# Sample attention in a hybrid decoder step: keys and values in ring slots of their own, the output gate's projections inside the loop

## Chip, cores and metric

The kernel runs on one core of one Trainium2 chip. The metric is the device time of one execution in microseconds, the median over runs. TensorE is called PE here, VectorE DVE, ScalarE ACT; SP is the engine that issues nearly all transfers.

## What is computed

One decoder layer for a prompt of 256 tokens and a group of 8 sample sequences of one token each (264 token columns in all, `NT`), all in float32. Cut to what matters here:

```
h    = RMSNorm(x) * (1 + scale1) + shift1
proj = h @ w_in        # q | k,v x3 | branch gates | DeltaNet q,k,v | a | b | out gate z | merge gates
# sample group, per sequence: three attentions with their own gates
o = g0 * attend(compressed keys/values) + g1 * attend(selected blocks of the paged cache) + g2 * attend(window)
# DeltaNet branch
o_dn = RMSNorm(gated_delta(q, k, v, a, b)) * silu(z)
x += gate1 * W_out(sigmoid(G_a) * (o @ w_br_a) + sigmoid(G_d) * (o_dn @ w_br_b))
x += gate2 * PEER(...)
```

The sample group's selected keys and values come from a paged cache through a page table: 8 pages of 128 rows for each of the 8 sequences. A row of a page holds both KV heads' keys (256 floats) and then both heads' values (256 floats). The window state `win` has, for each sequence, 128 partitions by 2048 floats: keys in the first half, values in the second. The output gate z is 8 tiles of 128 output columns (tiles `T_Z` to `T_Z`+7), needed only later, by the DeltaNet branch.

## The kernel before

**The ring.** All large operands pass through four slots of 2 MB in SBUF (`ring`, `SLOTS` = 4, 16 KB in each partition). SP issues the loads in program order. A load of use n of slot s waits for the counter `slot_used[s]` to reach n + 1, and counts `slot_full[s]` up, or `cache_full[s]` for cache pages and windows. PE (or DVE) counts `slot_used[s]` up once it has read the slot. A weight slot of `w_in` holds two tiles. `PAGED[s]` says how many uses of a slot are counted in `cache_full` and not in `slot_full`.

**Around the change the program goes as follows.** After the main projections come norms and rotations, then the compressed keys (PE L613 and L614, `cmp_done`). Then DVE and ACT work through the DeltaNet convolution (DVE L1646 and L1648 with ACT's Silu L1195, last L1198), while PE projects the output gate: `project` for slots 0 to 3 (the matmuls are L554: 32 of them for a slot, 128 for the four), each tile evacuated from PSUM by ACT (`evacuate`, L1142 and L1144). The evacuations stand behind the convolution in ACT's program. PE then transposes the prompt's values and the compressed values (L625 to L633). ACT copies these out (L1204 to L1209, `vt_evac`), and the 16 units of prompt attention start (L646 and on).

**Sample attention** is a loop over q = 0..3 written out, two sequences in each iteration. In an iteration:

1. PE waits for the pages and the window and computes scores (L704 compressed, L706 selected, L707 window) into PSUM banks 0 to 3.
2. DVE copies them to `SS` (L1713 to L1715) and signals `r_cmpmax` (L1717). ACT exponentiates the compressed part (L1242), DVE normalizes it and signals `r_imp`, PE sums the importance over heads (L711), DVE masks one block, takes maxima (L1727 to L1736), ACT exponentiates (L1246), DVE normalizes (L1738 to L1742, `r_norm`).
3. PE transposes the 13 tiles of probabilities (L716), ACT copies them out (L1250 to L1254, `r_evac`), PE multiplies by the values (L729, 104 matmuls, `bank[0]`), ACT copies the result (L1256), PE turns it (L738), ACT stores it (L1260, `r_out`).

For an iteration SP loads three slots of 2 MB: one sequence's eight pages (256 KB each, keys and values together; L312 is the read of the page number, L313 the transfer), the other's eight pages, and the windows of both (L360). These twelve items go round the four slots, so item n takes slot n mod 4. In the next iteration the first item is loaded one slot ahead; its second and third wait for slots that this iteration's value matmuls set free, the first of them half way through the values (after j == 1). Each page costs SP a read of the page number from `ptab` into a register and then a transfer.

After the loop ACT goes on with the decay rows (L1266 and on) and the head sums (PE L593).

Of the kernel before, what the change touches and what calls it, by code (L numbers as in the profile page):

```python
# [26 lines left out]
P = 128  # L27
D = 2048
KT = D // P
SEQ = 256  # L30
NS = 8
NT = SEQ + NS
# [27 lines left out]
PAGED = (3, 3, 3, 11)  # L60
# [52 lines left out]
def build_program(nc, I, O):  # L113
    with ExitStack() as ctx:
# [175 lines left out]
        slc_slot = [ring[:, s, :].rearrange("p (a v n) -> p a v n", a=PAGES, v=2) for s in range(SLOTS)]  # L290
# [4 lines left out]
        def _(sp):  # L295
# [12 lines left out]

            def load_pages(s, use, seq, name, dst):
                sp.wait_ge(slot_used[s], use + 1)  # L310
                for p in range(PAGES):
                    page = sp.value_load(ptab[0:1, bass.ds(seq * PAGES + p, 1)], min_val=0, max_val=POOL - 1)  # L312
                    sp.dma_start(dst(p), I[name][bass.ds(page, 1)].rearrange("a p (v n) -> p (a v) n", v=4)  # L313
                                 if name == "cache_cmp" else I[name][bass.ds(page, 1)].rearrange("a p n -> p (a n)")
                                 ).then_inc(cache_full[s], 16)
# [19 lines left out]
            for s in range(SLOTS):  # L335
                load(s, 15, I["w_in"][T_Z // 2 + s])
# [189 lines left out]
        def _(pe):  # L526
# [159 lines left out]

            pe.wait_ge(S["qpad_done"], 1)
            for q in range(4):
                items = [3 * q, 3 * q + 1, 3 * q + 2]
                slots = [n % 4 for n in items]  # L690
# [4 lines left out]
                for n in items:  # L695
                    before = [m for m in range(n + 1) if m % 4 == n % 4]
                    done = 16 * sum(1 if m % 3 == 2 else PAGES for m in before)
                    pe.wait_ge(cache_full[n % 4], done + (16 * PAGES * 8 if n % 4 == 3 else 0))
                wslot = ring[:, slots[2], :].rearrange("p (b n) -> p b n", b=2)
                for j in range(4):  # L700
# [4 lines left out]
                    for m in range(2):  # L705
                        pe.matmul(bank[1 + m][r, :], qs, slc_slot[slots[b]][:, 4 * m:4 * m + 4, 0, g * P:(g + 1) * P], **kw)  # L706
                    mm = pe.matmul(bank[3][r, :], qs, wslot[:, b, g * WIN:(g + 1) * WIN], **kw)  # L707
# [9 lines left out]
                mm.then_inc(S["r_turned"], 1)  # L717
                pe.wait_ge(S["r_evac"], q + 1)
                for j in range(4):
                    b, g, r = j // G, j % G, slice(32 * j, 32 * j + 32)  # L720
                    for a in range(13):
                        n = NC0 if a == 4 else P
                        if a < 4:
                            v = wslot[:, b, G * WIN + a * 256 + g * P:G * WIN + a * 256 + (g + 1) * P]
# [6 lines left out]
                    if j == 1:  # L731
                        mm.then_inc(slot_used[slots[0]], 1)
# [1527 lines left out]
```

## Time and profile before

| | |
|---|---|
| median of 3 runs | 3313.51 us (3309.18 to 3320.33) |
| the profiled execution | 3319.12 us |
| its span in the trace | 3317.3 us |
| PE busy | 2925.8 us (88%) |
| DVE busy | 1695.2 us (51%) |
| ACT busy | 965.3 us (29%) |
| mean granted TensorE clock | 0.926 of full |

Busy shares are averages over stages with different limits. The profile's chain of waits follows the work that ended last back from the end: at each step to what released it. Times in it are from the start of the span. A matmul of float32 appears in the trace as two matmul instructions, so a count of x64 is 32 matmuls of the program.

### The profile page before, as it was taken

The page shows a single profiled execution, that of the slowest core. Times are in us where ns is not written, and L with a number is a line of the kernel's source. Part 1 is how long each engine was busy: PE and PEld are TensorE (multiplying, and loading weights), DVE is VectorE, ACT ScalarE, POOL GpSimd, SP SyncE. Part 2 cuts the span into 40 slices and gives each one's busy share as a digit, 9 for nine tenths or more (in the row PEclk, how much of TensorE's full clock was granted, in tenths as well). Part 3 has the DMA queues.
Part 4 walks back from the last instruction along what each step waited for, and adds up shares of the span by engine and source line. Part 5 has one row for each costly group of instructions (what it writes and reads, how often), then busy time and mean ns, then how long its engine had stood idle before and what let it go on. Part 6 is the DMA issues. An engine that isn't in the chain of part 4 may idle for free.

```text
span 3317.3 us, 42568 instructions
## 1 busy us (share of the span) xinstructions
PE 2925.8 (88%) x16456; PEld 2463.2 (74%) x16456; DVE 1695.2 (51%) x2731; ACT 965.3 (29%) x1257; POOL 18.6 (1%) x21
## 2 busy tenths in 40 slices
PE   5799895684467879989889999999999999999999
PEld 2577773563256848879888888888887888888887
DVE  0154425551253150046535987777674666666665
ACT  1000001241121111123331135554443444444443
POOL 0000000000000000000000000000000000000000
PEclk8899997796678779989999999999999999999999
DMA  9565676113312036665433445566697788887885
GB/s 399 219 228 208 231 292 208 56 47 102 147 76 83 32 149 256 253 278 194 164 129 145 172 171 222 217 229 221 263 391 288 253 293 284 295 288 283 291 284 184
DMA packets 182494, 707.03 MB, mean 213 GB/s; under 512 B 20854, under 2 KB 119798, under 8 KB 144758
## 3 DMA queue, kind: packets, MB, share of 16 engines
q1 hardware_dynamic: 170726, 671.94, 54.7%
q10 hardware_dynamic: 9360, 16.85, 1.3%
q0 software_dynamic: 2304, 16.78, 1.3%
q8 instruction: 75, 1.23, 0.2%
q14 instruction: 29, 0.24, 0.0%
HBM read 662.81 MB, written 51.09 MB: 215 GB/s over the span
## 4 chain that ended last, share of the span: by engine, by line
PE 79%; DVE 10%; DMA 6%; SPq 2%; issue 2%; ACT 2%; DVEq 0%; ACTq 0%
PE psum L554 13%; PE psum L1039 12%; PE psum L1088 7%; PE psum L1090 7%; PE psum L1089 7%; PE psum L1040 6%; PE psum L998 5%; PE psum L914 3%; PE psum L915 3%; PE psum L916 3%; DMA ring<-in_w_ada 3%; PE psum L534 2%; PE psum L1019 2%; DMA ring<-in_w_in 1%; DVE xT L1572 1%
## 5 line engine op out<-in xcount | busy, mean ns | idle before, releaser
L554 PE MATMUL psum<-hT,ring 128*128 128x264 f32 x2560 | 602.4, 398 | 70.5 <-DMA ring<-in_w_in 33.6
L1995 DVE TENSOR_TENSOR w_lo<-ring,w_hi 128x1024 fp32r<-128x1024 f32 x464 | 545.0, 1219 | 196.5 <-ACT w_hi L1449 196.5
L554 PEld LDWEIGHTS psum<-hT,ring 128*128 128x128 f32 x2560 | 499.2, 196 | 168.8 <-issue 69.1
L1039 PE MATMUL psum<-h_both,w_hi 128*128 128x512 f32 x1664 | 593.1, 399 | 1.2 <-DVE h_both L2011 1.2
L1040 PE MATMUL psum<-h_both,w_lo 128*128 128x256 f32 x1664 | 466.0, 280 | 0.0
L1449 ACT ACTIVATE w_hi<-ring 128x1024 fp32r<-128x1024 f32 x464 | 451.9, 1045 | 32.8 <-ACT CK L1436 25.6
L1088 PE MATMUL psum<-w_hi,acts 128*128 128x512 f32 x1024 | 398.6, 389 | 0.5 <-DVE acts L2047 0.5
L1090 PE MATMUL psum<-w_hi,acts 128*128 128x512 f32 x1024 | 398.4, 389 | 0.0
L1089 PE MATMUL psum<-w_lo,acts 128*128 128x512 f32 x1024 | 398.4, 389 | 0.0
L1039 PEld LDWEIGHTS psum<-h_both,w_hi 128*128 128x128 f32 x1664 | 312.7, 188 | 79.4 <-issue 7.9
L1040 PEld LDWEIGHTS psum<-h_both,w_lo 128*128 128x128 f32 x1664 | 313.1, 188 | 0.0
L1540 DVE TENSOR_TENSOR adaT<-psum,params 128x18 f32 x48 | 8.5, 176 | 546.5 <-PE psum L543 546.5
L1088 PEld LDWEIGHTS psum<-w_hi,acts 128*128 128x128 f32 x1024 | 192.2, 188 | 40.4 <-DVE acts L2047 0.9
L1090 PEld LDWEIGHTS psum<-w_hi,acts 128*128 128x128 f32 x1024 | 192.2, 188 | 40.1
L1089 PEld LDWEIGHTS psum<-w_lo,acts 128*128 128x128 f32 x1024 | 192.2, 188 | 39.9
L1490 ACT ACTIVATE acts<-arena 128x1024 fp32r<-128x1024 f32 x64 | 67.9, 1061 | 368.6 <-DVE arena L2042 364.1
L998 PE MATMUL psum<-hT,ring 128*128 128x256 f32 x768 | 168.3, 382 | 2.7 <-ACT arena L1399 2.0
L998 PEld LDWEIGHTS psum<-hT,ring 128*128 128x128 f32 x768 | 146.8, 192 | 23.3 <-ACT arena L1399 2.2
L534 PE MATMUL psum<-ring,cstat 128*32 128x256 f32 x1536 | 108.4, 430 | 44.0 <-DMA ring<-in_w_ada 42.5
L1897 DVE TENSOR_TENSOR w_lo<-ring,wd_hi 128x1024 fp32r<-128x1024 f32 x96 | 111.0, 1218 | 52.1 <-ACT wd_hi L1363 52.1
L2003 DVE TENSOR_REDUCE CK<-psum 128x512 f32<-128x1024 f32 x52 | 63.7, 1224 | 143.1 <-PE psum L1040 143.1
L2042 DVE TENSOR_TENSOR arena<-arena 128x1024 f32<-128x1024 f32 x64 | 78.3, 1224 | 106.3 <-DMA arena<-route_w 106.2
(413 smaller groups left out, 3584.5 us busy)
## 6 DMA issues: line engine op xcount, KB each, us to landing
ring<-in_w_peer_u SPq DMA_DIRECT2D x64, 2048.0 KB, 8.7
ring<-in_w_peer_v SPq DMA_DIRECT2D x64, 2048.0 KB, 7.9
ring<-in_w_ada SPq DMA_DIRECT2D x48, 2048.0 KB, 12.2
ring<-in_w_in SPq DMA_DIRECT2D x42, 2048.0 KB, 8.0
arena<-gelu_scratch SPq DMA_DIRECT2D x64, 512.0 KB, 8.6
arena<-route_w SPq DMA_DIRECT2D x64, 512.0 KB, 9.4
ring<-in_cache_cmp SPq DMA_DIRECT2D x64, 256.0 KB, 3.4
ring<-in_cache_slc SPq DMA_DIRECT2D x64, 256.0 KB, 3.0
```

Of the source, the lines that this page charges most:

```text
L534: mm = pe.matmul(bank[4 + s % 2][g:g + 32, 0:256], cstat[:, k, :], w[:, k, :], start=(k < 4), stop=(k >= KT - 4), tile_position=(0, g))
L554: mm = pe.matmul(bank[b + j][:, 0:NT], w[:, k, j * P:(j + 1) * P], hT[:, k, :], start=(k == 0), stop=(k == KT - 1))
L914: pe.matmul(out, w_top, x_top, start=start, stop=False)
L998: mm = pe.matmul(bank[b + j][:, 0:SEQ], slot_kt(s)[:, k, j * P:(j + 1) * P], hT[:, k, 0:SEQ], start=(k == 0), stop=(k == KT - 1))
L1039: pe.matmul(out, top[:, k, c], h2_both[:, :, k, 0:SEQ], start=k == 0, stop=False)
L1040: mm = pe.matmul(out[:, SEQ:2 * SEQ], rest[:, k, c], h2_hi[:, k, 0:SEQ], start=False, stop=k == KT - 1)
L1088: pe.matmul(out, x[:, 0, j, tok], top[:, j, cols], start=begin, stop=False)
L1089: pe.matmul(out, x[:, 0, j, tok], rest[:, j, cols], start=False, stop=False)
L1090: mm = pe.matmul(out, x[:, 1, j, tok], top[:, j, cols], start=False, stop=end)
L1449: act.activation(w_hi[:, s % 2, cols], ring[:, s, cols], ACT.Copy).then_inc(S["expert_hi"], 1)
L1897: dve.tensor_tensor(w_lo[:, q % 4, r], ring[:, q % 4, r], dense_hi(q % 2, c), ALU.subtract).then_inc(S["split_lo"], 1)
L1995: dve.tensor_tensor(w_lo[:, s, cols], ring[:, s, cols], w_hi[:, s % 2, cols], ALU.subtract).then_inc(S["expert_lo"], 1)
```

## The change

The four slots get fixed parts in sample attention. Slot 0 holds the selected keys of both sequences of an iteration, slot 1 their values, slot 2 the window keys in its first half and the window values in its second, and slot 3 the output gate's weights, one slot's worth (2 tiles) per iteration. So a page is now fetched in two transfers of 128 KB, keys and values apart: 32 page transfers per iteration in place of 16. The window is fetched in two transfers of 1 MB. The projections of z leave their place ahead of the prompt attention. Their 32 matmuls for a slot are spread over the iteration by `z_part` (banks 2 and 3): 6 ahead of the importance sum, 18 ahead of the transposes, 4 ahead of the value matmuls, 4 behind them. ACT evacuates the two tiles at the end of each iteration.

```diff
-PAGED = (3, 3, 3, 11)
+PAGED = (4, 4, 4, 8)
...
+            def load_selected(s, use, q, dst):
+
+                sp.wait_ge(slot_used[s], use + 1)
+                for m in range(2):
+                    for p in range(PAGES):
+                        sp.dma_start(dst[:, m, p, :], I["cache_slc"][page_of(2 * q + m, p)].rearrange("a p n -> p (a n)")[:, 256 * s:256 * s + 256]
+                                     ).then_inc(cache_full[s], 16)
+
+            def load_window(q, half, dst, full):
+                sp.dma_start(dst, I["win"][2 * q:2 * q + 2, :, 1024 * half:1024 * half + 1024].rearrange("b p n -> p b n")).then_inc(full, 16)
...
-            for s in range(SLOTS):
-                load(s, 15, I["w_in"][T_Z // 2 + s])
+            load(3, 15, I["w_in"][T_Z // 2])
...
             for q in range(4):
-                for m in range(2):
-                    s, use = (3 * q + m) % 4, 16 + (3 * q + m) // 4
-                    load_pages(s, use, 2 * q + m, "cache_slc", lambda p: ring[:, s, 512 * p:512 * (p + 1)])
-                s, use = (3 * q + 2) % 4, 16 + (3 * q + 2) // 4
-                sp.wait_ge(slot_used[s], use + 1)
-                sp.dma_start(ring[:, s, :].rearrange("p (b n) -> p b n", b=2),
-                             I["win"][2 * q:2 * q + 2].rearrange("b p n -> p b n")).then_inc(cache_full[s], 16)
+                load_selected(0, 15 + q, q, slc_k)
+                if q == 0:
+                    sp.wait_ge(slot_used[2], 16)
+                else:
+                    sp.wait_ge(S["r_scores"], q)
+                load_window(q, 0, win_k, cache_full[2])
+                load_selected(1, 15 + q, q, slc_v)
+                sp.wait_ge(slot_used[2], 16 + q)
+                load_window(q, 1, win_v, cache_full[3])
+                if q < 3:
+                    load(3, 16 + q, I["w_in"][T_Z // 2 + q + 1])
...
-            for s in range(SLOTS):
-                project(s, 15, T_Z + 2 * s, 2 * s, 8 if s == 3 else 0)
-            pe.wait_ge(S["proj_evac"], T_END + 4)
+            pe.wait_ge(S["proj_evac"], T_Z + 4)
...
+            def z_part(q, first, last):
+
+                for n in range(first, last):
+                    j, k = n // KT, n % KT
+                    mm = pe.matmul(bank[2 + j][:, 0:NT], slot_kt(3)[:, k, j * P:(j + 1) * P], hT[:, k, :], start=(k == 0), stop=(k == KT - 1))
+                    if k == KT - 1:
+                        mm.then_inc(slot_used[3] if j else S["proj_mm"], 1)
...
+                pe.wait_ge(slot_full[3], 16 * (16 + q - PAGED[3]))
+                pe.wait_ge(S["r_cmpmax"], q + 1)
+                z_part(q, 0, 6)
...
+                z_part(q, 6, 24)
...
+                z_part(q, 24, 28)
                 pe.wait_ge(S["r_evac"], q + 1)
+                pe.wait_ge(cache_full[1], 16 * 2 * PAGES * (q + 1))
+                pe.wait_ge(cache_full[3], 16 * (PAGES * 8 + q + 1))
...
+                        if j == 3 and a == 3:
+                            mm.then_inc(slot_used[2], 1)
+                mm.then_inc(slot_used[1], 1)
+                z_part(q, 28, 32)
...
-            for s in range(SLOTS):
-                evacuate(s, 15, T_Z + 2 * s, T_Z // 2 + s, 2 * s)
...
+                evacuate(3, 15 + q, T_Z + 2 * q, T_Z // 2 + q, 2)
```

**Three places show how the instructions move.** The first is PE between the compressed keys and the first unit of prompt attention. Before (L554 is the output gate):

```order
L613 MATMUL psum<-CK,consts 128x504 x2
L614 MATMUL psum<-CP,consts 128x30
L554 MATMUL psum<-hT,ring 128x264 x128
L625 MATMUL psum<-consts,arena 128x128 x8
L627 MATMUL psum<-consts,CP 15x128 x2
L630 MATMUL psum<-consts,gates 128x24 x2
L633 MATMUL psum<-consts,CK 65x128 x16
```

Now, with line numbers of the changed program:

```order
L628 MATMUL psum<-CK,consts 128x504 x2
L629 MATMUL psum<-CP,consts 128x30
L638 MATMUL psum<-consts,arena 128x128 x8
L640 MATMUL psum<-consts,CP 15x128 x2
L643 MATMUL psum<-consts,gates 128x24 x2
L646 MATMUL psum<-consts,CK 65x128 x16
```

The 128 matmuls of the output gate are gone from this place.

The second is PE inside one iteration, from the last score to the first values. Before:

```order
L707 MATMUL psum<-ring,arena 32x512
L711 MATMUL psum<-impb,consts 128x14 [waits r_imp]
L716 MATMUL psum<-consts,xT 128x128 [waits r_norm]
L716 MATMUL psum<-consts,xT 128x128 x3
L716 MATMUL psum<-consts,xT 65x128
L716 MATMUL psum<-consts,xT 128x128 x8
L729 MATMUL psum<-ring,xT 32x128 [waits r_evac]
```

Now (L704 is `z_part`, L734 the importance sum, L740 the transposes, L756 the values):

```order
L726 MATMUL psum<-ring,arena 32x512
L704 MATMUL psum<-hT,ring 128x264 [waits r_cmpmax,slot_full3]
L704 MATMUL psum<-hT,ring 128x264 x5
L734 MATMUL psum<-impb,consts 128x14 [waits r_imp]
L704 MATMUL psum<-hT,ring 128x264 x18
L740 MATMUL psum<-consts,xT 128x128 [waits r_norm]
L740 MATMUL psum<-consts,xT 128x128 x3
L740 MATMUL psum<-consts,xT 65x128
L740 MATMUL psum<-consts,xT 128x128 x8
L704 MATMUL psum<-hT,ring 128x264 x4
L756 MATMUL psum<-ring,xT 32x128 [waits cache_full3,cache_full1,r_evac]
```

28 matmuls of z now stand between the scores and the values, and 4 more (not shown) between the values and the turn of the result.

The third is SP at the seam from the first iteration's loads to the second's. Before, the window of the first and the first page of the second:

```order
L313 DMA ring<-in_cache_slc 128x512
L360 DMA ring<-in_win 128x2x2048 [waits slot_used2]
L312 TENSOR_LOAD ptab [waits slot_used3]
L312 ISA x2
L313 ISA
```

Now, the last value page, the window's values, the next weights of z and the first key page of the second iteration:

```order
L323 DMA ring<-in_cache_slc 128x256
L327 DMA ring<-in_win 128x2x1024 [waits slot_used2]
L305 DMA ring<-in_w_in 128x4096 [waits slot_used3]
L311 TENSOR_LOAD ptab [waits slot_used0]
L311 ISA x2
L323 ISA
```

A load that waits for `slot_used[3]` now stands between the window's values of one iteration and the key pages of the next; the same order holds at the second and third seams.

## Rows read from the trace of the kernel before

**Rows 1.** The page: the chain that ended last, share of the span by engine.
```profile
PE 79%; DVE 10%; DMA 6%; SPq 2%; issue 2%; ACT 2%; DVEq 0%; ACTq 0%
```

**Rows 2.** The chain of waits in order of time: start us, us, what.
```profile
642.93 0.36 ACT arena L1198
...
643.72 31.18 PE psum L554 x128
...
676.90 1.91 PE psum L633 x16
678.83 1.88 ACT arena L1209
680.75 0.49 PE psum L646 x2
```

**Rows 3.** Timeline of ACT there: start, us, engine, line, operation, idle before.
```profile
653.56 0.39 ACT L1142 ACTIVATE arena<-psum 128x264 f32<-128x264 f32 x1 [9.15 <-PE psum L554]
...
677.00 1.02 ACT L1204 ACTIVATE arena<-psum 128x1024 f32<-128x1024 f32 x1 [1.69 <-PE psum L630]
...
678.18 0.18 ACT L1206 ACTIVATE GT<-psum 128x48 f32<-128x48 f32 x1
```

**Rows 4.** The chain of waits, first seam and second iteration of sample attention.
```profile
767.05 0.28 SPq L312
...
775.38 0.33 SPq L313
775.77 8.96 DMA ring<-in_win
784.87 0.40 PE psum L704 x2
...
795.01 0.45 ACT xT L1242 x2
...
796.25 0.62 PE psum L711 x2
...
804.98 3.05 PE psum L716 x13
```

**Rows 5.** Timeline at the same seam: page transfers on SP's queue, the turn on PE.
```profile
767.76 7.95 SPq L313 DMA_DIRECT2D ring<-in_cache_slc  x8
...
772.25 0.33 PE L738 MATMUL psum<-consts,osb 128*128 128x128 f32 x1 [0.37 <-ACT osb L1256]
```

**Rows 6.** Waits, 735 to 925 us: who for whom: us in total, times, longest.
```profile
ACT osb L1256 <- PE psum L729: 49.1, 4, 13.3
...
PE psum L704 <- DMA ring<-in_win: 37.7, 3, 13.0
```

**Rows 7.** The chain of waits: value matmuls of the fourth iteration.
```profile
912.69 10.35 PE psum L729 x104
```

**Rows 8.** The chain of waits: projections of one slot, in a busy and in a waiting stretch.
```profile
150.64 14.44 PE psum L554 x64
...
203.31 16.98 PE psum L554 x64
```

**Rows 9.** By windows: stretch, length, busy us (x) of PE, PEld, DVE, ACT, POOL, granted clock, DMA share, GB/s.
```profile
784.00:788.00 4.00, 3.13 (x10) 1.31 (x12) 0.00 (x0) 0.00 (x0) 0.00 (x0) 0.50 1.05 396
...
793.00:797.00 4.00, 0.61 (x2) 0.50 (x2) 2.66 (x9) 0.44 (x2) 0.00 (x0) 0.81 0.00 0
797.00:804.00 7.00, 0.00 (x0) 0.00 (x0) 4.67 (x13) 1.95 (x4) 0.00 (x0) 0.50 0.00 0
...
812.00:815.00 3.00, 3.00 (x18) 2.49 (x17) 0.00 (x0) 0.00 (x0) 0.00 (x0) 0.50 0.00 0
```

**Rows 10.** The page: issue of pages, KB each, median us from issue to landing.
```profile
ring<-in_cache_slc SPq DMA_DIRECT2D x64, 256.0 KB, 3.0
```

**Rows 11.** By windows: eight pages being issued; then a window landing alone.
```profile
768.00:776.00 8.00, 4.21 (x41) 3.75 (x38) 0.00 (x0) 0.53 (x3) 0.00 (x0) 0.94 0.73 212
...
777.00:785.00 8.00, 0.13 (x2) 0.16 (x3) 0.00 (x0) 0.00 (x0) 0.00 (x0) 0.50 0.99 383
```

More of the change, by code:

```diff
@@ L288, in slot_kt @@
             return ring[:, s, :].rearrange("p (k n) -> p k n", k=KT)
-        slc_slot = [ring[:, s, :].rearrange("p (a v n) -> p a v n", a=PAGES, v=2) for s in range(SLOTS)]
+        slc_k, slc_v = (ring[:, s, :].rearrange("p (b a n) -> p b a n", b=2, a=PAGES) for s in range(2))
+        win_k, win_v = (ring[:, 2, 2048 * i:2048 * (i + 1)].rearrange("p (b n) -> p b n", b=2) for i in range(2))
         block = ctx.enter_context(nc.Block())
@@ L307, in tile_of, with page_of @@
                 return I[name][bass.ds(n, 1)].rearrange("a p n -> p (a n)")
+            def page_of(seq, p):
+                return bass.ds(sp.value_load(ptab[0:1, bass.ds(seq * PAGES + p, 1)], min_val=0, max_val=POOL - 1), 1)
             def load_pages(s, use, seq, name, dst):
@@ L311, in load_pages @@
                 for p in range(PAGES):
[L312 to L315, printed above, removed]
+                    sp.dma_start(dst(p), I[name][page_of(seq, p)].rearrange("a p (v n) -> p (a v) n", v=4)).then_inc(cache_full[s], 16)
+            def load_selected(s, use, q, dst):
[6 more added lines that the diff above has]
+                sp.dma_start(dst, I["win"][2 * q:2 * q + 2, :, 1024 * half:1024 * half + 1024].rearrange("b p n -> p b n")).then_inc(full, 16)
             sp.wait_ge(S["consts_in"], 16 * 6)
@@ L694, in _ @@
                     pe.wait_ge(S["r_out"], q)
[L695 to L699, printed above, removed]
+                    pe.wait_ge(S["proj_evac"], T_Z + 2 * q + 4)
+                pe.wait_ge(cache_full[0], 16 * 2 * PAGES * (q + 1))
+                pe.wait_ge(cache_full[2], 16 * (q + 1))
                 for j in range(4):
@@ L705, in _ @@
                     for m in range(2):
-                        pe.matmul(bank[1 + m][r, :], qs, slc_slot[slots[b]][:, 4 * m:4 * m + 4, 0, g * P:(g + 1) * P], **kw)
-                    mm = pe.matmul(bank[3][r, :], qs, wslot[:, b, g * WIN:(g + 1) * WIN], **kw)
+                        mm = pe.matmul(bank[1 + m][r, :], qs, slc_k[:, b, 4 * m:4 * m + 4, g * P:(g + 1) * P], **kw)
+                    if j == 3:
+                        mm.then_inc(slot_used[0], 1)
+                    mm = pe.matmul(bank[3][r, :], qs, win_k[:, b, g * WIN:(g + 1) * WIN], **kw)
                 mm.then_inc(S["r_scores"], 1)
+                pe.wait_ge(slot_full[3], 16 * (16 + q - PAGED[3]))
+                pe.wait_ge(S["r_cmpmax"], q + 1)
+                z_part(q, 0, 6)
                 pe.wait_ge(S["r_imp"], q + 1)
                 pe.matmul(bank[4][:, 0:14], cst("gsum"), impb[:, 0, 0:14], start=True, stop=True).then_inc(S["r_impsum"], 1)
+                z_part(q, 6, 24)
                 pe.wait_ge(S["r_norm"], q + 1)
@@ L727, in _ @@
                         else:
-                            v = slc_slot[slots[b]][:, a - 5, 1, g * P:(g + 1) * P]
+                            v = slc_v[:, b, a - 5, g * P:(g + 1) * P]
                         mm = pe.matmul(bank[0][r, 0:P], PTS[0:n, a, 32 * j:32 * j + 32], v, start=(a == 0),
                                        stop=(a == 12), tile_position=(0, 32 * j))
-                    if j == 1:
-                        mm.then_inc(slot_used[slots[0]], 1)
-                    if j == 3:
-                        mm.then_inc(slot_used[slots[1]], 1)
-                pe.wait_ge(slot_used[slots[1]], 17 + items[1] // 4 + 1)
-                pe.nop().then_inc(slot_used[slots[2]], 1)
+                        if j == 3 and a == 3:
+                            mm.then_inc(slot_used[2], 1)
+                mm.then_inc(slot_used[1], 1)
+                z_part(q, 28, 32)
                 pe.wait_ge(S["r_oevac"], q + 1)
@@ L1254, in _ @@
                 act.activation(PTS[:, 12, :], bank[7][:, 0:P], ACT.Copy).then_inc(S["r_evac"], 1)
-                act.wait_ge(slot_used[(3 * q + 1) % 4], 17 + (3 * q + 1) // 4 + 1)
+                act.wait_ge(slot_used[1], 17 + q)
                 act.activation(osb[:], bank[0][:, 0:P], ACT.Copy).then_inc(S["r_oevac"], 1)
```

6 lines of the change are left out of this document (2 added, 4 removed).

## The prediction

> **What bounds the kernel now.** I read the page first, then the chain of waits in order of time around the change, then the waits of sample attention, the timeline of ACT, PE and SP there, and last the windows for clock and transfer rates. PE carries 79% of the chain [rows 1], but at the two places that the change touches it is not PE's throughput alone that sets the time.
>
> The first place is the output gate. The convolution ends with ACT's last Silu at 642.93 + 0.36 = 643.29 us. Only then can ACT evacuate z tiles, and PE does the second half of z alone, 643.72 to 674.90 us; the first unit of prompt attention starts at 680.75 [rows 2]. The first half of z is hidden beside the convolution. So the path from the end of the convolution to the first unit is 680.75 - 643.29 = 37.5 us long.
>
> The second place is the seam between two iterations of sample attention. SP starts the next iteration's missing eight pages when half the values are multiplied, needs 7.95 us for them, issues the window at 775.77, and the scores start at 784.87 [rows 4, 5]. PE waits 37.7 us for windows at the three seams together [rows 6]. From the end of the values to PE's last turn of the result are another 0.37 + 0.33 us [rows 5], so the seams hold 37.7 + 3 x 0.7 = 39.8 us between the end of the values and the next scores.
>
> **The change part by part.**
>
> *The output gate leaves its place.* After the Silu only the copies remain: L1204 to L1206 end 678.36 - 677.00 = 1.36 us after they start [rows 3], L1209 takes 1.88 [rows 2], with some 0.1 between them 3.4 us. PE's transposes for them (L625 to L633) then lie beside the convolution and cost nothing. Gain: 37.5 - 3.4 = 34.1 us. But PE now enters the units after a long rest. A slot's projections took 14.44 us in a busy stretch and 16.98 after a wait for a load, 2.5 us lost to the start [rows 8]. The units are chains through three engines, of which PE is a part, so I take +1.0, between 0 and +2.5.
>
> *z inside the iterations.* 14.44 us for 64 instructions is 0.45 us for a matmul of the program at full clock, 0.90 at half [rows 8]. The first 6 start when ACT's L1242 starts (795.01), and the importance sum could start at 796.25 [rows 4], so 1.2 us are covered. At full clock they take 2.7 (+1.5 late), at half clock 5.4 (+4.2). The granted clock falls in just this stretch (0.81 over 793 to 797, then 0.50) [rows 9], so I take a value between the two: +2.7 in each iteration, +10.8 in all (+6.0 to +16.8).
> The next 18 take 8.1 us, and DVE and ACT need 804.98 - 796.25 - 0.62 = 8.1 us from the sum to the transposes [rows 4]: +0.1 each, +0.4, with a clock at full by then. The next 4 (1.8 us) lie beside ACT's copies of the turned probabilities and cost nothing. The last 4 (1.8 us) stand between the values and the release of slot 3; they come with the seam.
>
> *A warmer PE gains something back.* The transposes, 13 in 3.05 us now at half clock [rows 4], would take 13/16 x 1.91 = 1.55 us at the rate of L633 [rows 2]: -1.5 x 4 = -6.0. The four value parts take 49.1 us with ACT's wait for them, the last of them only 10.35 [rows 6, 7], at full clock. If all go at that rate, -(49.1 - 4 x 10.4) = -7.4. If the clock doesn't hold, both gains go.
>
> *The seam.* Here is the cost. Key pages have a slot of their own, free since the scores, and could be fetched during the iteration. But the load of the next z weights stands ahead of them in SP's program and waits for slot 3, which PE releases only with the last z matmul, 1.8 us after the values. SP waits there, and behind it stand all 16 key pages and the window's keys, with PE behind these. From the release: SP reacts in 0.25, issues z and reads the first page number, in all 1.35 us to the first page (a page read at 767.05 was issued at 767.76 [rows 4, 5], plus one transfer's 0.33 and the reaction). Eight pages took 7.95 us of which the last transfer's own issue is 0.33 [rows 4], so a page costs 7.62/7 = 1.09, and 15 more 16.35. Then 0.4 to the window. A 128 KB page should cost SP as much as one of 256 KB: 0.33 us of a page is the transfer's issue and the rest is the read of the number. The window's keys, 1 MB: 256 KB land in 3.0 us [rows 10], 2 MB in 9.0 [rows 4]; on the line between them 1 MB takes 5.6 (3.0 to 9.0). Sum: 1.8 + 1.35 + 16.35 + 0.4 + 5.6 + 0.1 = 25.6 us, against 13.3 now; three seams: 76.7 - 39.8 = +36.9.
> The Trainium skill (DMA: Bandwidth & Descriptors, "Anatomy of one DMA — SWDGE (gpsimd) path") fits a transfer's time, for those that GpSimd issues, as about 2.0 us plus its bytes at 436 GB/s; as an estimate by that page the window's keys would land in 4.4 us, and the sum below would be 3.6 us lower. This case's 2 MB window took 8.96, where the fit gives 6.8, so the trace is slower than the page.
> The transfers themselves keep up: eight pages of 256 KB used 0.73 of the engines over their 8 us, and a window alone ran at 383 GB/s [rows 11]; 2 MB of z and 2 MB of pages need about 5.5 + 16 x 0.4 = 12 us of the 18. The value pages and the window's values are issued behind the keys and are complete about 12.4 + 5.6 = 18 us after the scores start, 25 before the values need them at 809.9 - 784.9: hidden, with 7 us to spare. If that cover went, the values would start late by what is missing.
>
> *The end.* After the fourth iteration the turn of the result stands behind 1.8 us of z, and ACT has two evacuations of 0.39 us [rows 3] ahead of the decay rows: +2.6. Loads for the stages after the loop come as early as before; in the later stages nothing changes.
>
> **Sum.** -34.1 + 1.0 + 10.8 + 0.4 - 6.0 - 7.4 + 36.9 + 2.6 = +4.2 us. The profiled execution took 3319.1, so 3323.3 us. That execution is 5.6 us above the median of the runs shown, 3313.5; against the median the same sum would read 3317.7, and the range takes that in. I count 0.3% (10 us) as the least that a measurement of this kernel can tell from no change.
>
> **The rivals.**
>
> *The clock stays low (slower).* z in the loop pays only at full clock. For it: scores start at half clock after each wait (0.50 over 784 to 788), the clock falls again while DVE works, and in the second iteration it was still 0.50 at 812 to 815 though PE had been busy with values since 809.9 [rows 9]. Against it: in rows 8 a start costs only 2.5 us, that is about 5 us at half clock. If PE works at half clock for the first 10 us of z in each iteration, the 24 matmuls ahead of the transposes take 10.8 + 5.0 = 15.8 us and the importance sum 0.6, where the stretch from 795.01 to 804.98 has 10.0 [rows 4]: +6.4 in place of 2.8, so 3.6 x 4 = 14.4 us more: 3337.7 us. It decides from about 6 us at half clock on: 10.8 + 3.0 + 0.6 - 10.0 = +4.4 in each iteration brings the total past +10.
> The Trainium skill (TensorE: Matmul & The Clock Gate, "HAM oscillation — how this bites in real kernels") says that a PE that waits for a transfer in each round starts each round at half clock; the trace agrees at the three seams, and since the seams already have that wait, that page would add nothing to the sum.
>
> *The window's keys land late (slower).* If 1 MB takes the full 9.0 us because z and value pages share the queue: +3.4 x 3, 3333.5 us. Against it: rows 11.
>
> *Everything warm and quick (faster).* First 6 of z at full clock (-4.8) and the window at 3.0 us (-7.8): 3310.7, just short of or just over the line.
>
> *Pages issue faster (faster).* Were a half page to cost SP a third less, 0.72 us: -0.37 x 15 x 3 = -16.6, 3306.7 us. Against it: the read of the page number doesn't shrink with the page.
>
> *The change does what it seems made for (faster).* If the key pages were fetched during the iteration, the seams would shrink to 1.8 us each: 3323.3 - 3 x 23.8 = 3252 us. Against it: SP's order at the seams, where the z load waits for `slot_used[3]` ahead of the pages.
>
> **How the numbers follow.** Forecast as reckoned 0.61; clock low 0.16; window late 0.07; warm and quick 0.08; faster issue 0.06; pages early 0.02. The first case alone spans about 3313 to 3331 us. Faster by over 0.3%: 0.06 + 0.02, a third of warm and quick, and 0.02 of the forecast's own spread, about 0.13. Slower: most of clock low (0.14) and window late (0.06), and 0.10 of the forecast's spread, whose upper end is 3331: 0.30. Within: 0.57. The range takes in the clock case and the quick case: 3309 to 3338 us, which leaves out faster issue, pages early and the far ends.
>
> **What would show it.** First unit of prompt attention at 646 to 648 us. At each seam SP's z load directly behind PE's last z matmul, then 16 pages 1.09 us apart, the window's keys landing 5 to 6 us after issue, and PE waiting for them about 24 us at a time, some 72 in all. The importance sum 1.5 to 4 us later after the scores than now, transposes in about 1.6 us, values in 10.4. The sample loop as a whole (first scores to the last store) longer by about 36 us. The forecast is wrong if PE waits at a seam for anything but the window's keys, if the pages come closer together, or if the transposes still take 3 us.

## The result, and the profile after

The changed kernel takes 3320.77 us in the median of 20 executions (3315.96 to 3326.58), the kernel before 3312.95 us (20 executions, 3304.97 to 3331.27). The ratio is 1.0022 with a 95% interval of 1.0012 to 1.0032, so the change costs about 8 us. That is within the 0.3% that the prediction counted as the same, and 2.5 us below the forecast of 3323.3, which stood on the one profiled execution of before, 6.2 us above its median of 20.

| | before | after |
|---|---|---|
| the profiled execution | 3319.12 us | 3322.74 us |
| its span in the trace | 3317.3 us | 3320.9 us |
| last Silu to first unit of prompt attention | 37.5 us | 3.2 us |
| the units, to the first scores of sample attention | 56.1 us | 61.4 us |
| first scores to the last store of sample attention | 187.2 us | 228.9 us |
| three seams, values' end to next scores | 39.8 us | 78.6 us |

The page's share of the chain by engine answers to [rows 1]. SP's queue has gained a point.

```profile
PE 80%; DVE 9%; DMA 5%; SPq 3%; issue 2%; ACT 1%; DVEq 0%; ACTq 0%
```

The chain of waits of after around the end of the convolution (start us, us, what) answers to [rows 2, 3]. Behind the Silu of L1223 stand only ACT's copies, and the first unit starts at 643.26.

```profile
639.69 0.37 ACT arena L1223
640.09 1.02 ACT arena L1226
641.11 0.25 ACT arena L1227
641.46 1.77 ACT arena L1231
643.26 0.79 PE psum L659 x2
```

The chain of the first iteration and its seam answers to [rows 4, 7]: 12 and 36 matmul instructions of z (L704) ahead of and behind the importance sum, the transposes (L740), the values (L756), the last 8 of z, and then the window's keys. The transposes take 1.65 us in place of 3.05, and the values 10.34.

```profile
714.57 4.47 PE psum L704 x12
719.17 8.11 PE psum L704 x36
727.29 1.65 PE psum L740 x13
...
730.80 10.34 PE psum L756 x104
741.14 1.99 PE psum L704 x8
...
761.39 5.87 DMA ring<-in_win
767.79 1.82 PE psum L723 x3
```

The timeline of SP's queue across that seam answers to [rows 5]. The z load (L305) goes out at 743.14, directly behind PE's last z matmul (741.14 + 1.99 = 743.13). The 16 key pages and the window's keys (L327) follow it.

```profile
743.14 0.34 SPq L305 DMA_DIRECT2D ring<-in_w_in  x1
744.60 16.74 SPq L323 DMA_DIRECT2D ring<-in_cache_slc  x16
761.39 0.43 SPq L327 DMA_DIRECT2D ring<-in_win  x1
762.60 17.18 SPq L323 DMA_DIRECT2D ring<-in_cache_slc  x16
```

The waits of 735 to 935 us (who for whom: total, times, longest) answer to [rows 6]. PE waits 72.4 us for the window's keys where it waited 37.7.

```profile
ACT osb L1278 <- PE psum L756: 41.7, 4, 10.4
...
PE psum L721 <- DMA ring<-in_win: 72.4, 3, 24.3
```

### The profile page after: what moved, and what is told of

Read it like the earlier page. It is cut to its first block, busy times and chain, and to the rows that moved or that the text cites. A ratio compares the mean times of both kernels' runs of the same rounds, so it can differ in the third digit from the quotient of the medians.

```text
span 3320.9 us, 42957 instructions
## 1 busy us (share of the span) xinstructions
PE 2918.1 (88%) x16456; PEld 2455.4 (74%) x16456; DVE 1695.7 (51%) x2731; ACT 965.0 (29%) x1257; POOL 18.6 (1%) x21
## 4 chain that ended last, share of the span: by engine, by line
PE 80%; DVE 9%; DMA 5%; SPq 3%; issue 2%; ACT 1%; DVEq 0%; ACTq 0%
PE psum L569 12%; PE psum L1064 12%; PE psum L1114 7%; PE psum L1113 7%; PE psum L1115 7%; PE psum L1065 6%; PE psum L1023 5%; PE psum L939 3%; PE psum L940 3%; PE psum L941 3%; DMA ring<-in_w_ada 2%; PE psum L549 2%; PE psum L1044 2%; PE psum L704 2%; PE psum L756 1%
## 5 line engine op out<-in xcount | busy, mean ns | idle before, releaser
L569 PE MATMUL psum<-hT,ring 128*128 128x264 f32 x2304 | 538.3, 396 | 40.6 <-DMA ring<-in_w_in 33.4
L569 PEld LDWEIGHTS psum<-hT,ring 128*128 128x128 f32 x2304 | 446.4, 195 | 128.1 <-issue 42.5
L1472 ACT ACTIVATE w_hi<-ring 128x1024 fp32r<-128x1024 f32 x464 | 451.9, 1045 | 32.8 <-ACT CK L1459 25.6
L1115 PEld LDWEIGHTS psum<-w_hi,acts 128*128 128x128 f32 x1024 | 192.2, 188 | 39.8
L1023 PEld LDWEIGHTS psum<-hT,ring 128*128 128x128 f32 x768 | 146.7, 191 | 23.3 <-ACT arena L1422 2.2
## 6 DMA issues: line engine op xcount, KB each, us to landing
ring<-in_w_ada SPq DMA_DIRECT2D x48, 2048.0 KB, 12.3
```

The costliest lines, as they stand in the source:

```text
L569: mm = pe.matmul(bank[b + j][:, 0:NT], w[:, k, j * P:(j + 1) * P], hT[:, k, :], start=(k == 0), stop=(k == KT - 1))
L1023: mm = pe.matmul(bank[b + j][:, 0:SEQ], slot_kt(s)[:, k, j * P:(j + 1) * P], hT[:, k, 0:SEQ], start=(k == 0), stop=(k == KT - 1))
L1115: mm = pe.matmul(out, x[:, 1, j, tok], top[:, j, cols], start=False, stop=end)
L1472: act.activation(w_hi[:, s % 2, cols], ring[:, s, cols], ACT.Copy).then_inc(S["expert_hi"], 1)
```

## The experiments

All times are medians with their range; a ratio is to the kernel before, run on the same chip, with its 95% interval. The kernel before had a median of 3316.44 us beside e1 to e4, 3312.61 beside e5, e6, e8 and f, 3313.30 beside e9 and e10, and 3314.37 beside e11 and e12, so a difference of medians across these groups can be some 3 us off. "The stretch" is the time from the end of the last Silu to the head sums behind sample attention, in the profiled execution: 284.0 us before, 297.3 us after.

### e1: the key pages ahead of the z load

The theory was that the place of one load in SP's program makes the seam. This kernel moves nothing else.

```diff
+            load_keys(0)
             for q in range(4):
...
-                if q < 3:
-                    load(3, 16 + q, I["w_in"][T_Z // 2 + q + 1])
+                if q < 3:
+                    load_keys(q + 1)
+                    load(3, 16 + q, I["w_in"][T_Z // 2 + q + 1])
```

`load_keys(q)` holds the two statements of the changed kernel that load iteration q's key pages and window keys, with their waits.

> The changed kernel with SP's order alone altered: the key pages and the window's keys of iteration q + 1 are issued ahead of the load of the next z weights. My theory (the z load, which waits for slot 3, holds back the 16 key pages, and the seam is 17 us of issue and 6 us of landing behind it): key pages go out during the iteration, PE's wait for the window's keys falls from 72 us at three seams to at most 15 us, the seams from 78.6 us to 5 to 15 us, and the time to about 3250 to 3262 us, 60 to 70 us below the changed kernel. SP then has two groups of 16 pages, 17 us each, in each iteration of some 40 us and is nearly bound itself. Rival (the wait is one for bandwidth or for the landing itself, whatever the order): the seams stay above 15 us each and the time at 3290 us or more.

Measured: 3255.16 us (3250.39 to 3262.89), ratio 0.9829 (0.9809 to 0.9848). That is 66 us below the changed kernel (64 by the two ratios). The waits of e1 from 700 to 860 us, cut to the one for the window:

```profile
PE psum L725 <- DMA ring<-in_win: 4.4, 1, 4.4
```

72.4 us of waiting for the window have become 4.4, at one seam. The timeline of SP's queue in e1 shows why it is that one:

```profile
738.86 17.19 SPq L323 DMA_DIRECT2D ring<-in_cache_slc  x16
756.09 0.43 SPq L327 DMA_DIRECT2D ring<-in_win  x1
757.29 17.05 SPq L323 DMA_DIRECT2D ring<-in_cache_slc  x16
774.39 0.44 SPq L327 DMA_DIRECT2D ring<-in_win  x1
775.90 0.34 SPq L305 DMA_DIRECT2D ring<-in_w_in  x1
777.01 16.84 SPq L323 DMA_DIRECT2D ring<-in_cache_slc  x16
```

From 738.86 on SP has no pause: it issues the second iteration's value pages and then the third's key pages, 17 us each, and the third's scores wait for the latter. Order was the whole of the seam; SP's issue is the next bound.

### e3: the ring's part alone

```diff
-PAGED = (4, 4, 4, 8)
+PAGED = (3, 3, 3, 11)
...
-            load(3, 15, I["w_in"][T_Z // 2])
+            for s in range(SLOTS):
+                load(s, 15, I["w_in"][T_Z // 2 + s])
...
-                if q < 3:
-                    load(3, 16 + q, I["w_in"][T_Z // 2 + q + 1])
...
+            for s in range(SLOTS):
+                project(s, 15, T_Z + 2 * s, 2 * s, 8 if s == 3 else 0)
...
-                z_part(q, 6, 24)
```

The other calls of `z_part` and the evacuations inside the loop are gone too, and the four evacuations of the kernel before are back. Without z's uses, the loads of sample attention wait for the last scores (keys) or the last values instead of slot counters, and the weights behind the loop wait for the fourth iteration's in the same way.

> The ring's part of the change alone: z stands at its old place ahead of the prompt attention, with its four slots and its evacuations; sample attention has keys, values and windows in slots 0 to 2 and no load of z between them. Theory (the halves in slots of their own are good, only the z load ruins them): key pages go out while the values are multiplied, the seams fall from 39.8 us of the kernel before to 5 to 15, so 3280 to 3290 us, 25 to 35 below the kernel before. Rival (32 page transfers in place of 16 cost SP twice as much and SP becomes the bound of the loop, 36 us or more for each iteration): seams of 10 us or more and at most 20 us gained.

Measured: 3277.58 us (3274.84 to 3279.71), ratio 0.9887 (0.9870 to 0.9904), 35 us below the 20 executions of before (3312.95) and 39 below those beside it (3316.44). The waits of e3 from 728 to 886 us, cut to those for transfers, and for DVE ahead of the transposes:

```profile
PE psum L731 <- DVE xT L1753: 32.5, 4, 8.1
...
PE psum L718 <- DMA ring<-in_win: 3.6, 1, 3.6
PE psum L746 <- DMA ring<-in_win: 3.2, 1, 3.2
```

So split slots are a gain in themselves: PE waits 6.8 us for windows, where it waited 37.7 before. The gain is at or past the upper end of the 25 to 35 us that were expected. SP's issue shows here too, at one seam (3.6) and once at the values (3.2).

### e4: z ahead of the prompt attention, but in eight banks

In the kernel before each of the eight tiles has a bank of its own already, but no tile starts until the fourth tile ahead of it has been evacuated. This kernel drops that wait and changes nothing else.

```diff
-                    pe.wait_ge(S["proj_evac"], t + j + 1)
+                    if not ahead:
+                        pe.wait_ge(S["proj_evac"], t + j + 1)
...
+            pe.wait_ge(S["proj_evac"], T_Z + 4)
             for s in range(SLOTS):
-                project(s, 15, T_Z + 2 * s, 2 * s, 8 if s == 3 else 0)
+                project(s, 15, T_Z + 2 * s, 2 * s, 8 if s == 3 else 0, ahead=True)
```

> The kernel before with one thing altered: the eight tiles of z go to eight PSUM banks and PE doesn't wait for evacuations between them, so that all 128 matmuls can run beside the convolution (56 us). Theory (the 34 us that the change takes out ahead of the prompt attention are a wait for ACT's evacuations, not PE's throughput): the first unit starts some 24 to 28 us earlier, at 653 to 657 us in place of 680.75, and the time falls by about 25 us to 3288. Rival (PE is slow there for want of clock or of loads): less than 15 us.

Measured: 3295.72 us (3287.51 to 3302.82), ratio 0.9950 (0.9931 to 0.9970), 17 to 21 us below before, by which of its medians is taken (3312.95, or 3316.44 beside these runs). The timeline of PE (all 256 instructions of z between 589.64 and 645.45, some not recorded) and then the chain of waits:

```profile
589.64 55.81 PE L555 MATMUL psum<-hT,ring 128*128 128x264 f32 x249
```

```profile
647.47 1.91 PE psum L635 x16
...
649.40 1.88 ACT arena L1211
...
651.33 0.61 PE psum L648 x2
```

The first unit starts at 651.33 in place of 680.75, or 8.8 us after the last Silu in place of 37.5. So 28.7 of the 34.3 us that the change gains in front of the units needed no move into the loop at all: they were waits for evacuations. The median shows some 20 of them; the range of its four executions is 15 us wide, and the rest stays open.

### f: the two together, without z in the loop

> The ring's part alone (e3) and z in eight banks ahead of the prompt attention (e4) together, so no z in the loop. Theory (the two places are independent, their gains add): e3's 39 us and e4's 21 us below the kernel before give 3257 us (3252 to 3260). Rival (they share a bound, for instance the window and pages come late when the units start earlier): above 3265.

Measured: 3258.97 us (3251.71 to 3261.22), ratio 0.9826 (0.9804 to 0.9847). The two places are independent, and z outside the loop does as well as e1 with z inside it: the intervals of f and e1 lie on one another.

### e2: what z costs inside the loop

This kernel leaves out 14 of the 16 matmuls of each z tile, so its gate is incomplete; it serves as a price only.

```diff
                     j, k = n // KT, n % KT
+                    if k not in (0, KT - 1):
+                        continue
```

> The changed kernel with 14 of the 16 matmuls of each z tile left out (the gate z is then only a part of its sum); loads, waits and evacuations stay. It prices z inside the loop. If z costs what the trace of the changed kernel suggests: the importance sum comes 12 us earlier over four iterations, the end of z behind the values 1.5 us less at each of four places (6 us), while the stretch from the sum to the transposes stays at 8.1 us since DVE and ACT set it; against that the clock, no longer held up by z, drops: transposes 3 us in place of 1.65 (+5.6) and values 12 in place of 10.4 (+6). Together between 0 and -8 us. Rival (z keeps nothing warm and is pure cost): transposes and values keep 1.65 and 10.4 us, -18 us. Second rival (z's matmuls are free): no change in where the sum stands.

Measured: 3320.84 us (3315.47 to 3327.02), ratio 1.0014 (0.9998 to 1.0030), the changed kernel's time. The chain of e2 in its first iteration:

```profile
724.85 3.04 PE psum L742 x13
...
729.76 11.98 PE psum L758 x104
```

Without z the transposes are back at 3.04 us and three of the four value parts at 11.98, 12.19 and 13.34 us (the fourth takes 10.34). Together that is 5.6 + 6.5 = 12.1 us lost. Gained are 3.1 us in an iteration ahead of the transposes (in the first they start 12.3 us after the scores in place of 15.4) and 1.5 behind the values, 18 us in all. These rows say -6, the stretch of the profiled execution -9 (288.3 us; the units and the first scores are 3 us shorter in it as well), and the medians 0, with intervals of some 5 us to either side. z in the loop pays for most of itself by the clock that it keeps up. The rival without any such gain (-18 us) is out.

### e5: the page numbers read ahead of the wait

```diff
+            def read_numbers(q):
+                numbers[q] = [page_of(2 * q + m, p) for m in range(2) for p in range(PAGES)]
...
-                        sp.dma_start(dst[:, m, p, :], I["cache_slc"][page_of(2 * q + m, p)]
+                        sp.dma_start(dst[:, m, p, :], I["cache_slc"][numbers[q][m * PAGES + p]]
...
                 if q < 3:
+                    read_numbers(q + 1)
                     load(3, 16 + q, I["w_in"][T_Z // 2 + q + 1])
```

> The changed kernel with SP's order of transfers kept, but the 16 page numbers of an iteration are read into registers once, ahead of the z load that waits for slot 3, and serve the key pages and the value pages. Theory (SP's issue, 1.09 us a page and most of it the read of the number, sets the seam): the reads disappear behind the values, a page costs SP 0.35 us, and the seam falls by 16.4 - 5.6 = 10.8 us less what the queue's bandwidth takes back: 2 MB of z, 2 MB of pages and 1 MB of window at 383 GB/s are 13.7 us, so seams of 16 to 18 us in place of 26.2 and 3290 to 3298 us. If issue alone counted, 15 us and 3287. Rival (the transfers themselves set the pace, the reads are hidden): seams stay above 23 us and the time above 3311.

Measured: 3301.07 us (3293.14 to 3304.47), ratio 0.9955 (0.9936 to 0.9973), 20 us below the changed kernel. SP's queue and the waits for the window (700 to 910 us) in e5:

```profile
739.41 0.34 SPq L305 DMA_DIRECT2D ring<-in_w_in  x1
739.97 8.54 SPq L328 DMA_DIRECT2D ring<-in_cache_slc  x16
748.56 0.43 SPq L332 DMA_DIRECT2D ring<-in_win  x1
```

```profile
PE psum L728 <- DMA ring<-in_win: 50.7, 3, 17.0
```

And e5's window of 740 to 756 us (length, busy of PE, PEld, DVE, ACT, POOL, clock, DMA share, GB/s):

```profile
740.00:756.00 16.00, 0.00 (x0) 0.00 (x0) 0.00 (x0) 0.34 (x2) 0.00 (x0) 0.57 1.00 350
```

Sixteen pages take 8.5 us in place of 16.7, so half of a page's 1.09 us was the read of its number. The wait falls by 7.2 us a seam: 8.2 by the pages, 0.9 because the first page follows the z load sooner (0.56 us in place of 1.46), less 1.9 that the window's keys take longer (7.7 us behind their issue in place of 5.9). A second limit comes up there: the transfers run at a share of 1.00 and 350 GB/s. The time is 3 us above the expected range, and the seams are 19.0 us in place of 16 to 18. Two things had been reckoned too low: a page costs 0.53 us and not 0.35, and 5 MB were to go at 383 GB/s; some value pages, issued from 749.17 us on, share the engines with the window's keys as well. No run separates the two, but with the engines at 1.00 a quicker issue could have gained little. The order of loads is worth 66 us, the price of a page 20.

### e6 and e8: toward a faster kernel

e6 is e1 with z's first tile in bank 7, beside the columns of the last transpose, so that it needn't wait for DVE.

```diff
-                    mm = pe.matmul(bank[2 + j][:, 0:NT], slot_kt(3)
+                    z = bank[3][:, 0:NT] if j else bank[7][:, P:P + NT]
+                    mm = pe.matmul(z, slot_kt(3)
...
-                pe.wait_ge(S["r_cmpmax"], q + 1)
                 z_part(q, 0, 6)
```

> The kernel with the keys ahead (e1), and the first z tile of each iteration goes to free columns of PSUM bank 7, so that its first 6 matmuls start right behind the scores and don't wait for DVE's copies out of banks 2 and 3. Theory (the importance sum is late because z starts only with r_cmpmax): the 2.6 us that PE waits there cover most of z, the importance sum follows r_cmpmax after 0.7 to 2 us in place of 3.0 to 4.7, which is 2.6 us in each iteration; in the second iteration SP's 36 us of pages take it back, so 3247 to 3251 us, 5 to 8 below e1. Rival (the order of z on PE doesn't matter, DVE and ACT set the iteration): within 3 us of e1.

Measured: 3249.42 us (3247.35 to 3251.63), ratio 0.9803 (0.9783 to 0.9823). The timeline of PE in e6 (the first 6 matmuls of z, right behind the scores), and then the chain of waits: the exponential, the importance sum (L738), and the next 18 of z only behind it.

```profile
712.35 2.94 PE L709 MATMUL psum<-hT,ring 128*128 128x264 f32 x12
```

```profile
714.98 0.45 ACT xT L1268 x2
716.22 0.39 PE psum L738 x2
716.62 8.11 PE psum L709 x36
```

From the exponential's start to the sum are 1.24 us again, as many as in [rows 4], so z delays it no longer. As expected the second seam takes part of it back (its wait for the window is 6.8 us in place of 4.4). Against e1 the medians differ by 5.7 us, and the intervals of the two overlap.

e8 has both edits, e5's registers and e6's bank, on top of e1.

> The two edits before on top of the keys ahead: page numbers read once and kept in registers, z's first matmuls right behind the scores. SP's work in an iteration falls from 36 to some 24 us, so the wait of 4.4 us for the window's keys at the second seam goes too: 10 + 4 us below e1, 3239 to 3244 us. Rival (SP isn't the bound at the second seam but the landing is): 3245 to 3250.

Measured: 3241.10 us (3237.61 to 3245.74), ratio 0.9781 (0.9764 to 0.9799). Of the kernels that compute the whole result it is, with e10 and e12, the fastest: 2.2% below the kernel before. All that e8's PE still waits for of transfers between 700 and 850 us is z's own weights:

```profile
PE psum L716 <- DMA ring<-in_w_in: 3.3, 3, 1.2
```

Three iterations start 35.0 us apart (703.68, 738.73, 773.77, 808.74), where the changed kernel's are 62.7, 63.9 and 62.4 apart.

### e9 to e12: the clock in the units

The units took 61.4 us in place of 56.1, and behind 54 us of rest their first 17.7 us ran at a granted clock of 0.50. The first row is of after, the second of e3, whose PE comes to the units from work, and which is at full clock from 688 us on (columns as above).

```profile
643.26:661.00 17.74, 16.09 (x59) 13.53 (x60) 11.16 (x55) 8.58 (x34) 0.00 (x0) 0.50 0.00 0
```

```profile
688.00:731.63 43.63, 38.50 (x257) 31.07 (x256) 32.06 (x157) 29.72 (x124) 0.00 (x0) 1.00 0.00 1
```

So PE was given work ahead of the units: matmuls whose result nobody reads.

```diff
+            pe.wait_ge(slot_full[3], 16 * (16 - PAGED[3]))
+            pe.wait_ge(S["conv_silu"], 24)
+            for n in range(38):
+                pe.matmul(bank[7][:, P:P + NT], slot_kt(3)[:, n % KT, 0:P], hT[:, n % KT, :], start=True, stop=True)
```

The gates' transposes go to a free part of bank 6 for it. e11 and e12 have 34 matmuls and wait for 23.

> The changed kernel with 38 matmuls of z's first tile run for nothing (into a free bank, overwritten later) in the last 20 us of the convolution, so that PE enters the prompt attention from work and not from 54 us of rest. Theory (the 5 us by which the units took longer than before are the clock, at half for 18 us after the rest): the units start at full clock and take 53 to 56 us in place of 61.4, and the time falls by 4 to 8 us, to 3313 to 3317. Rival (the units are slower for another reason, such as the page transfers that now run beside them): 59 us or more, no change in the time.

> The same filler in the kernel with all three edits (e8), whose units took 59.9 us. Theory: 53 to 56 us, 3234 to 3238 us in place of 3241. Rival: no change, 3241; or the filler runs past the last Silu and delays the first unit, above 3241.

> The changed kernel with the filler of e9 cut from 38 to 34 matmuls and started one convolution tile (2.2 us) earlier, so that it ends before ACT's copies and doesn't delay the first unit, as e9's did by 3.5 us. Theory (the clock costs the changed kernel 7 us in the units): first unit 3.2 to 3.8 us after the last Silu, units in 53 to 56 us, 5 to 8 us gained, 3313 to 3316 us. Rival (what the units gain is lost again behind them, for instance in clock falls at the units' end that differ from run to run): within 3 us of 3321.

> The same shorter filler in the kernel with all three edits (e8). Theory: 3234 to 3237 us in place of 3241. Rival: 3239 to 3243.

| | median us (range) | ratio | units us | stretch us |
|---|---|---|---|---|
| after | 3320.77 (3315.96 to 3326.58) | 1.0022 (1.0012 to 1.0032) | 61.4 | 297.3 |
| e9, filler | 3321.09 (3315.48 to 3330.15) | 1.0027 (1.0016 to 1.0038) | 52.9 | 290.1 |
| e11, shorter | 3325.53 (3316.69 to 3331.90) | 1.0034 (1.0021 to 1.0048) | 58.2 | 290.7 |
| e8 | 3241.10 (3237.61 to 3245.74) | 0.9781 (0.9764 to 0.9799) | 59.9 | 206.4 |
| e10, filler | 3240.03 (3235.48 to 3248.15) | 0.9773 (0.9758 to 0.9788) | 55.6 | 209.3 |
| e12, shorter | 3242.32 (3236.97 to 3243.76) | 0.9778 (0.9762 to 0.9793) | 59.8 | 210.2 |

The profiles of e9 and e10 show the expected units, 52.9 and 55.6 us. None of the four times came as the theory had it, and e11's lies above its rival's range too (within 3 us of 3321). e9's filler ran some 4 us too long, as its ACT and PE rows show (copies done at 642.27, first unit at 646.62). The shorter filler doesn't delay the first unit by more than about 1 us, and yet nothing is gained. The windows of e11 show where it goes:

```profile
644.00:649.00 5.00, 4.54 (x27) 3.63 (x25) 2.28 (x12) 2.80 (x8) 0.00 (x0) 1.00 0.01 2
649.00:651.00 2.00, 0.24 (x1) 0.24 (x2) 1.90 (x11) 1.38 (x7) 0.00 (x0) 0.76 0.00 0
651.00:663.00 12.00, 12.00 (x45) 9.93 (x45) 6.88 (x34) 5.93 (x28) 0.00 (x0) 0.50 0.00 0
```

The units begin at full clock, PE waits for the first softmax (0.24 us busy in 2), the clock falls, and the next 12 us run at 0.50. The slow piece is 12 us in place of 17.7, and begins later. Whether rest ahead of the units costs the changed kernel the expected 7 us stays open. Each filler also put the first unit off, to 7.5 (e9), 7.2 (e10), 4.3 (e11) and 4.5 us (e12) behind the last Silu in place of 3.2. Front and units together are therefore 4.2 us shorter in e9 and 2.1 in e11 than in after, and 0.2 shorter in e10 and 1.2 longer in e12 than in e8, in profiled executions. The medians show no gain, but there was little to be gained in any of the four. What decides in an execution whether the clock recovers after that fall, as in e3 and e9, or stays down, as in e11, e12 and f, was not found.

## Why the prediction was right, and where only by luck

**The front.** The gain of 34.1 us was 34.3 (37.5 to 3.2). e4 adds that most of it was a wait and could be had in place.

**The units.** This term was mis-sized: +1.0, between 0 and +2.5, was taken from how a slot's projections start after a wait. It measured +5.3 in the profiled pair (61.4 us), as much in e6, and 59.8 to 59.9 us in e1, e2, e5 and e8, which is +3.7. The units are short pieces in a chain through three engines, and the clock stayed at 0.50 for their first 17.7 us, though PE was busy for 16.1 of them; why isn't shown. The row was one of another kind of work, whose start had cost 2.5 us. The 1.5 us between the two groups lie at the end of the units, where the clock falls once more: in after it stays down through the first scores, in e1 for some 3 us (windows of after and of e1).

```profile
698.00:707.00 9.00, 8.59 (x32) 5.85 (x33) 0.00 (x0) 1.58 (x5) 0.00 (x0) 0.50 0.01 2
```

```profile
698.00:707.00 9.00, 8.59 (x51) 5.06 (x50) 0.00 (x0) 1.47 (x5) 0.00 (x0) 0.91 0.01 2
```

**z ahead of the importance sum.** +10.8 was forecast; the sum follows `r_cmpmax` by 4.60, 4.74, 3.05 and 4.73 us in place of 1.24, which is +12.2. The value between the clocks was near enough; three of the four ran at about half clock. The 18 behind it took 8.11 us as reckoned.

**The warmer PE.** Transposes -5.6 (forecast -6.0) and values -7.4 (forecast -7.4; 49.1 - 4 x 10.4 is 7.5). e2 shows the same from the other side: take z out and both come back. The first rival, that the clock stays low, was wrong for this part, and a step that the forecast didn't hold came in its place: the scores take 7.35, 8.29, 8.73 and 8.30 us in place of 5.99, 7.71, 7.62 and 7.32, +4.0. The prediction had said that the rule on waits for transfers "would add nothing to the sum", since the seams had such a wait already. They had, but behind the seams the scores ran at 0.50 for some 4.5 to 5.5 us in place of 2.5 to 3.7, which is 2.7 of the 4.0 us. The other 1.4 are the first iteration's scores, which have no seam before them and began slow behind the fall at the end of the units. That the longer wait (24 us in place of 13) is the cause isn't shown: behind three waits of 17 us e5's clock stayed down for 2.5 to 5.3 us, and behind e6's one wait of 6.8 us for some 6 (windows of e6).

```profile
784.00:790.00 6.00, 6.00 (x23) 2.64 (x26) 0.00 (x0) 0.00 (x0) 0.00 (x0) 0.50 1.01 388
```

**The seam.** Every step stood in the trace as forecast (only the 0.25 us of reaction of SP is in no row: the z load goes out 0.01 us behind the last z matmul), and e1, e3 and e5 each took one of them away and found it.

| step of the first seam | forecast us | measured us |
|---|---|---|
| z behind the values | 1.8 | 1.99 |
| z load to the first page | 1.35 | 1.46 |
| 16 pages, first to last | 16.35 + 0.33 | 16.74 |
| window's keys landing | 5.6 | 5.87 |
| together, to the scores | 25.6 | 26.25 |

The three seams are 78.6 us, +38.8 for a forecast +36.9. The estimate by the Trainium skill (DMA: Bandwidth & Descriptors, "Anatomy of one DMA — SWDGE (gpsimd) path") was 4.4 us for the window's keys, by a fit for transfers that GpSimd issues; the rows show 5.87, 6.04 and 6.04 here, so the line through the trace's own rows was the better guide. That SP's price doesn't shrink with the page was right: 128 KB pages come 1.09 us apart.

**The sum.** In the profiled pair the stretch grew by 13.3 us, where the forecast had +4.2, and the execution as a whole by only 3.6. Its 9.1 us more are the units (+4.3), the scores (+4.0), z ahead of the importance sum (+1.4), the seams (+1.9) and the transposes (+0.4), less the time from the sum to the transposes (1.7 us shorter over four iterations where +0.4 was forecast: -2.1), the end (+1.95 for +2.6) and the front (-0.2). The rest of the program, which is the same in all kernels, took 3025.4 us in the profiled execution of after (3322.7 - 297.3) and 3035.1 in that of before, and between 3026 and 3039 in those of the twelve experiments. So one profiled pair says no more than about 10 us either way, and the 20 executions on each side are what says +7.8. Of the 9.1 us the last 1.5 of the units and the 1.4 of the first scores are not in every execution: e6 has both as well, but e1, e2, e5 and e8 had 59.8 to 59.9 us, and first scores at full clock.

**What was luck.** That 3320.77 lies so near 3323.3 is luck in part. The forecast was +4.2 on an execution of 3319.12, and the medians moved by +7.8 from 3312.95: a base 6.2 us too high and a sum 3.6 us too low nearly cancel. The steps of the seam and of the front were right in mechanism and size; the units and the scores were not, and the profiled pair hid that too, because the unchanged rest of the program was 9.7 us shorter in it.

**The rivals.** The window's keys did not land late (5.87 to 6.04 us), and half pages were not issued faster. First z matmuls at full clock came in one iteration of four, and no window landed in 3.0 us, so the quick case did not come. The pages early, 3252 us by the prediction, is what e1 made by another order of loads: 3255.16.

## What to carry to other kernels

When a change gives a stream slots of its own, read the issuing queue's program at the seam before anything else: one load with a late wait, placed ahead of loads whose buffers are long free, cost 66 us here and turned a gain of 1.7% into a loss. Take a change of two parts apart: the split slots alone were worth 35 us (e3), and the move of z could be had for some 20 without moving it (e4). And price a clock after a rest by rows of the same kind of work, short pieces by short pieces.

## What was unexpected

- Half of what a page costs SP is the read of its number: 1.09 us apart with it, 0.53 with the numbers kept in registers (e5, 16 pages in 8.5 us).
- With the reads gone, 2 MB of z, 2 MB of key pages and 1 MB of window keep the transfer engines full (e5): a share of 1.00 at 350 GB/s over 16 us, and the window's 1 MB lands in 7.7 us in place of 5.9, beside value pages that are issued behind it.
- A PE that enters a chain of short pieces at full clock can lose it within some 5 us and be held at 0.50 for 12 (e11); work put ahead of such a chain moved or shortened the slow piece in the profiles and gained nothing in the medians.
- Fast profiled stretches didn't show in the medians: e2, e9 and e11 were 7 to 9 us shorter in theirs than after was, and their medians are the same or, for e11, higher.
